# Who makes the low parts of the streamed weights: all but the first two chunks on VectorE

**Profiler page.** One profiled execution on the slowest core, in us unless ns is written; L12 is line 12 of the kernel. 1 busy time (PEld: TensorE's weight loads), 2 busy tenths in 40 slices (PEclk: granted clock), 3 DMA queues, 4 the chain that ended last, 5 costly groups with the idle time before them and its releaser, 6 DMA issues.

```text
span 493.3 us, 6442 instructions; the slowest of 8 cores (489.3 to 493.3 us)
## 1 busy us (share of the span) xinstructions
PE 445.1 (90%) x2428; PEld 376.4 (76%) x2428; DVE 341.5 (69%) x374; ACT 270.5 (55%) x371; POOL 122.2 (25%) x85
## 2 busy tenths in 40 slices
PE   0599989599979999999999999998779989999993
PEld 0487878377779878988799878996658868878882
DVE  1689499998861365364652445545887999998995
ACT  2776567669522343254341335245657968768573
POOL 1399722514100000030000010003242333424200
PEclk9779999979989999999999999999989999999998
DMA  8950699939801101072010311749989999999941
GB/s 172 336 194 8 189 258 308 333 121 277 270 1 49 44 36 44 2 202 98 1 43 1 86 43 44 209 116 302 323 300 256 307 326 331 333 329 324 329 148 44
DMA packets 25517, 88.01 MB, mean 178 GB/s; under 512 B 3600, under 2 KB 4112, under 8 KB 25488
## 3 DMA queue, kind: packets, MB, share of 16 engines
q1 hardware_dynamic: 25488, 87.60, 57.3%
HBM read 87.07 MB, written 0.52 MB: 178 GB/s over the span
## 4 chain that ended last, share of the span: by engine, by line
PE 66%; DVE 21%; ACT 5%; issue 4%; DMA 2%; SPq 0%; POOL 0%; POOLq 0%; ACTq 0%; DVEq 0%
PE banks L972 57%; DVE w_lo L752 14%; PE banks L998 4%; ACT w_hi L604 3%; PE banks L1132 2%; DMA x_tile<-in_x_dram 2%; PE banks L1107 1%; PE banks L1110 1%; DVE h_lo L752 1%; DVE b L825 1%; DVE x_tile L765 1%; DVE probs L867 0%; DVE gu L943 0%; ACT q L664 0%; DVE k L773 0%
## 5 line engine op out<-in xcount | busy, mean ns | idle before, releaser
L752 DVE TENSOR_TENSOR w_lo<-w_raw,w_hi 128x1024 fp32r<-128x1024 f32 x119 | 186.9, 1614 | 16.2 <-ACT w_hi L604 15.7
L604 ACT CAST w_hi<-w_raw 128x1024 fp32r<-128x1024 f32 x148 | 148.1, 1050 | 18.4 <-PE banks L972 16.1
L544 POOL TENSOR_TENSOR w_lo<-w_raw,w_hi 128x1024 fp32r<-128x1024 f32 x29 | 78.5, 2707 | 154.9 <-ACT w_hi L604 154.7
L972 PE MATMUL banks<-w_hi,h_hi 128*128 128x256 f32 (+1 forms) x304 | 93.7, 308 | 1.2 <-DVE k L773 1.2
L972 PE MATMUL banks<-w_lo,h_hi 128*128 128x256 f32 (+1 forms) x304 | 92.6, 305 | 0.0
L972 PE MATMUL banks<-w_hi,h_lo 128*128 128x256 f32 (+1 forms) x304 | 92.5, 304 | 0.0
L972 PEld LDWEIGHTS banks<-w_hi,h_hi 128*128 128x128 f32 x304 | 59.4, 195 | 3.8 <-DVE k L773 1.7
L972 PEld LDWEIGHTS banks<-w_lo,h_hi 128*128 128x128 f32 x304 | 59.5, 196 | 2.0
L972 PEld LDWEIGHTS banks<-w_hi,h_lo 128*128 128x128 f32 x304 | 59.3, 195 | 2.1
L972 PE MATMUL banks<-h_hi,w_hi 128*128 128x512 f32 x128 | 51.9, 406 | 1.9 <-DVE h_lo L752 1.4
L972 PE MATMUL banks<-h_hi,w_lo 128*128 128x512 f32 x128 | 50.9, 398 | 0.0
(11 more groups left out here) (188 smaller groups left out, 766.8 us busy)
## 6 DMA issues: line engine op xcount, KB each, us to landing
w_raw<-in_stream_dram SPq DMA_DIRECT2D x148, 512.0 KB, 9.2
x_tile<-in_x_dram SPq DMA_DIRECT2D x8, 512.0 KB, 13.5
gain_mix<-in_g_mix_dram SPq DMA_DIRECT2D x1, 512.0 KB, 8.4
pos_raw<-const_pos_dram SPq DMA_DIRECT2D x1, 512.0 KB, 14.2
distance<-const_distance_dram SPq DMA_DIRECT2D x1, 512.0 KB, 4.6
gate_f<-in_b_branch_gate_dram SPq DMA_DIRECT2D x1, 512.0 KB, 6.9
gate_a<-in_b_branch_gate_dram SPq DMA_DIRECT2D x1, 512.0 KB, 7.8
x_own<-in_x_dram SPq DMA_DIRECT2D x1, 512.0 KB, 5.2
```

What stands on the lines that cost most here:

```text
L544: nc.gpsimd.tensor_tensor(w_lo_buf[slot(i)][:], w_raw[slot(i)][:], w_hi_buf[i % HI_SLOTS][:].bitcast(F32), ALU.subtract)\
L604: nc.scalar.copy(w_hi_buf[i % HI_SLOTS][:], w_raw[slot(i)][:]).then_inc(w_hi, 1)
L752: return nc.vector.tensor_tensor(dst, src, hi.bitcast(F32), ALU.subtract)
L972: ins = nc.tensor.matmul(out_ap, a, b, start=first and q == 0, stop=last and q == 2)
```

**Starting point.**

| what | value |
|---|---|
| median of 3 runs | 493.95 us (493.35 to 530.81) |
| profiled execution, span of its slowest core | 493.3 us |
| TensorE matmul, busy | 445.1 us (90%) |
| VectorE, busy | 341.5 us (69%) |
| ScalarE, busy | 270.5 us (55%) |
| GpSimd, busy | 122.2 us (25%) |
| `w_lo` on VectorE, all | 119 chunks, 186.9 us, mean 1614 ns |
| `w_lo` on GpSimd, all | 29 chunks, 78.5 us, mean 2707 ns |
| chain that ended last | PE 66%; DVE 21%; ACT 5%; issue 4%; DMA 2% |
| of it, `w_lo` on VectorE | 14% |

**Task.**

```python
h = rmsnorm(x, g_mix)
u = h @ w_in                                  # fourier | q | k | v
y_f = fourier_mix(u_f) @ w_fourier_out        # 2-D DFT, real part
y_a = diff_attention(q, k, v, ...) @ w_attn_out
merged = gates[0] * y_f + gates[1] * y_a      # gates = sigmoid(h @ w_branch_gate + b)
x = x + merged @ w_o
h2 = rmsnorm(x, g_ffn)
x = x + (silu(h2 @ w_ffn_gate) * (h2 @ w_ffn_up)) @ w_ffn_down
h3 = rmsnorm(x, g_ple)
x = x + sigmoid(h3 @ w_ple_gate) * (p @ w_ple_proj)
return rmsnorm(x, g_final)
```

**Modification.** One condition is cut from the function that says which chunks are GpSimd's, and GpSimd's loop over the steps no longer makes chunks. The 27 chunks between go to VectorE, which makes them in the order of the stream; TensorE's waits follow, since they ask the same function.

```diff
-POOL_EVERY = 5
...
 def on_pool(j):
 
-    return j < len(BESIDE_NORM) or FIRST["Q", 0, 0] <= j < FIRST["PP", 0, 0] and j % POOL_EVERY == POOL_EVERY - 1
+    return j < len(BESIDE_NORM)
...
                     pool.wait_ge(r_sq, n + 1)
                     inverse_rms(r_rstd[:, n:n + 1], r_mean[:, n:n + 1], eps_col[:], r_inv)
-                if MAKES_CHUNKS[s]:
-                    own_los_until(USED[s] + HI_SLOTS)
```

**Outcome.** Run time went down by 2.7%.

With VectorE making all low parts but the first two the kernel took 480.68 us (median of 4 runs, 479.89 to 481.66) against 494.06 us before: a ratio of 0.9731, with a 95% interval of 0.9717 to 0.9746, or 13.4 us less. One run of before, at 530.81 us, and one of a later experiment, at 516.28 us, were disturbed and are left out of the ratios. Without the first of them the median of before is 493.95 us and the gain 13.3 us.

A forecast was written before the change was run, and what follows sets the result against it. Before and after the attention, VectorE and TensorE were taken to bound in turn, loads close behind. Hold-up of 8.5 us less 3.6 us given back won 4.9 us, gaps and clock 2 us: 494 - 7 = 487 us, range 481 to 492.5 us.

The forecast's parts named there:

- VectorE ends less busy: Whole kernel: 47.6 us of excess over the median low part goes away against 32.8 us added, some 15 us less busy.
- the hold-up on the chain, 8.5 us: On the chain, 10 VectorE low parts take 20.6 us where the median gives 12.1 us: 8.5 us of hold-up.
- three pieces of the chain: Chain pieces of 7.15, 4.42 and 9.04 us, holding 10 VectorE low parts, from which the hold-up was taken.
- the work given back, 3.6 us: On the chain, one GpSimd chunk falling to VectorE in each of three pieces costs 3.6 us, leaving 4.9 us won.
- the gaps and the clock: TensorE idle 6.9 us of 85 to 110 us and 5.6 us of 345 to 370 us, clocks 0.86 and 0.93: 2 us more.
- in the attention TensorE is busy all the time and nothing moves: In the attention, TensorE is always busy, so the change wins nothing there.
- the part behind the attention: After the attention, where chunks come fast, TensorE or the loads would bound next, where most of the remaining 15 us lies.
- The forecast of 517 us: Excess stays: VectorE's added chunks cost 18 us after 345 us, some 5 us earlier; slower by over 2% had chance 0.06.

**Why the prediction was wrong: the direction and the mechanism held, and the gain was sized at half.**

The prediction was 487 us with a range from 481 to 492.5 us; measured were 480.68 us, a gain of 13.4 us where 7 us were forecast.

**The main cause** of the gain is that GpSimd no longer holds up VectorE. With 13 GpSimd instructions that nobody waits for added to the kernel after, it took 501.1 us instead of 480.7 us, and VectorE's longest low part from 370 us on rose from 1.23 to 3.43 us. TensorE's clock is a part of the same gain, not a cause apart: the gaps that the hold-up made or lengthened were followed by stretches at 1.2 GHz.

**Right, in part by luck: VectorE ends less busy.** From the excess of the mean low part (1.614 us) over the median (1.214 us) the prediction had some 15 us less in spite of 27 more low parts, all of it in the low parts. VectorE's busy time went from 341.5 to 326.7 us, 14.8 us less, but only 11.9 us of that are low parts; the other 2.9 us are instructions the prediction didn't count.

**The step that failed: the hold-up on the chain, 8.5 us.** The prediction took it from three pieces of the chain with 10 VectorE low parts. The chain of before holds 22 pieces with 43 of them, 70.9 us or 14% of the span; among those left out are

```profile
82.03 4.23 DVE w_lo L752 x3
...
119.27 3.07 DVE w_lo L752 x2
...
356.18 6.14 DVE w_lo L752 x4
...
387.26 4.97 DVE w_lo L752 x3
...
399.04 4.48 DVE w_lo L752 x2
```

By the same working all 43 give 70.9 - 43 x 1.214 = 18.7 us of hold-up, an estimate. The runs bear out the larger size. From the first product with `ft_hi` (the output of the Fourier mixing), near 111 us, to the last with `x1t_hi` (the input of the feed-forward part), near 458 us, the prediction had one piece, 3.0 us of hold-up, and at most 2 us of gaps and clock. With the 27 low parts made by nobody at all this stretch was 13.0 to 15.8 us shorter than before, on all eight cores.

One of the three pieces was also put down to the wrong instruction. The two low parts from 94.6 us on stood beside GpSimd's share of `b_lo`, the low part of an operand of the Fourier mixing, which the change leaves with GpSimd. The timeline of before, core 4, and that of after, core 6:

```profile
94.55 4.51 DVE L752 TENSOR_TENSOR w_lo<-w_raw,w_hi 128x1024 fp32r<-128x1024 f32 x2
95.45 2.52 POOL L580 TENSOR_TENSOR b_lo<-b,b_hi 128x1024 fp32r<-128x1024 f32 x1 [3.37 <-ACT b_hi L709]
```

```profile
91.16 4.51 DVE L749 TENSOR_TENSOR w_lo<-w_raw,w_hi 128x1024 fp32r<-128x1024 f32 x2
92.06 2.52 POOL L579 TENSOR_TENSOR b_lo<-b,b_hi 128x1024 fp32r<-128x1024 f32 x1 [3.98 <-ACT b_hi L706]
```

On the chain of after the piece stays at 4.42 us, as long as it was, so its 2.0 us of the 8.5 us could not be won. Behind it TensorE still stands idle for 4.9 us on core 6 (5.6 us before), and its clock still falls near 97 us. Of the hold-up in the piece near 56 us a part stayed too: the kernel after has four low parts there in 6.08 us, 1.2 us over the median, beside GpSimd's `xs_lo`.

**Of about the right size: the work given back, 3.6 us.** The prediction charged three low parts that VectorE would make on the path. With the 27 made by nobody, the stretch from the first product with `ft_hi` to the first with `x1t_hi` is 4.2 to 5.0 us shorter on every core than with VectorE making them. Among the feed-forward products it is 84.5 us either way, so nothing was given back there: VectorE has slack (27.3 of 30 us busy from 400 to 430 us) and the added work lies in it. The time of the slowest core alone doesn't show this (0.9725 and 0.9731 of before).

**Too small as well: the gaps and the clock.** The prediction gave 2 us to TensorE's idle time and low clock together. Spare matmuls in the gaps of the kernel before, with the hold-up unchanged, won 3.5 us by themselves, 494.45 to 490.91 us. The change itself took the stretches at half clock between 90 and 370 us on core 6 from 13.6 us to 3.4 us, and shortened the gaps as well: that of the first head's second transposes went from 3.45 to 1.47 us.

**Wrong: "in the attention TensorE is busy all the time and nothing moves".** What the change moved there lies ahead of 150 us: the attention's first steps lie in the stretch from 125 to 150 us, where TensorE was busy 21.55 of 25 us at a clock of 0.93. Between the first and the last transposes of `probs` the kernel after needs 198.0 us instead of 201.5 us: 2.0 us is the shorter gap, and 1.5 us is the run of 168 matmuls behind it, 24.24 us before and 22.74 us after (core 4), which before began at half clock.

**Right in direction, small in size: the part behind the attention.** The prediction took the loads and TensorE to bound next, and they do. The chain of the kernel after in this stretch, slowest core (start us, us, what):

```profile
364.85 13.64 PE banks L969 x60
...
378.93 16.37 PE banks L969 x72
...
395.74 16.36 PE banks L969 x72
...
412.54 15.03 PE banks L969 x66
...
427.58 17.48 DMA w_raw<-in_stream_dram
```

TensorE carries the chain from 365 to 428 us almost without a break, and then a load. Still, 3.7 to 4.8 us came from the feed-forward stretch: its products took 84.5 us instead of 88.2 us on core 6, and with the change made only ahead of it the kernel took 485.5 us.

The forecast of 517 us, if the long low parts were not GpSimd's doing, did not come about, since they were, though not all of them its low parts'.

What stays open: how much of the 13.4 us is clock and how much is hold-up, as they overlap. The spare matmuls removed all the half-clock stretches between 90 and 370 us for 3.5 us; the change left one of 3.4 us, near 97 us, which speaks for somewhat less. But VectorE was still held up in that run, so a faster TensorE may have won less there than it could. No run separates the two within the kernel after. Open is also why the slowest core gained nothing when the 27 low parts were left out: in the one execution that was traced it waited 11.9 us for a load near 73 us.

**What to carry to other kernels.**

Before work is shared between VectorE and GpSimd, look at the spread of one VectorE instruction in the trace, not at its mean: a median of 1.21 us with a longest one of 3.43 us says that something holds it up. Then see, for each long one, what GpSimd does in the same microseconds: the one near 95 us stood beside an instruction that the change left alone, and stayed. The helper costs more here (1.87 us of VectorE for each GpSimd instruction) than the 1.22 us it takes off. When the hold-up is priced from the chain, add up all its pieces and not the longest few. The work given back costs something only where VectorE has no slack: some 5 us for the low parts ahead of the feed-forward products, nothing for the 13 within. Read this from every core and stretch, since the slowest core alone can hide it. And count the gaps of TensorE twice, once as idle time and once for the half-clock stretch that can follow them.

**What the runs showed of the hardware that I had not expected.**

Work that nobody waits for can lengthen a kernel by a good part of its own time: 13 GpSimd subtractions of 2.6 us each (median) made the kernel 20.4 us longer, 1.6 us apiece. The other way round, 51 matmuls whose results are overwritten made it 3.5 us shorter. In the trace of before, a gap of TensorE of 3.45 us, ending at 135.9 us on core 6, was followed by 3.4 us at a granted clock of 0.5 from 136.8 us on; with the gap filled to 0.44 us, or shortened to 1.47 us by the change, that stretch did not come. The Trainium skill, page "TensorE: Matmul & The Clock Gate", Part 1, says that the throttled state is the default and that activity releases it. On the second half the trace agrees: the clock was back at 1.00 near 140.4 us, while matmuls ran. The first half it doesn't bear out at its start, where the granted clock reads 1.00 from 0 to 8 us without a matmul and falls to 0.5 only after 17 us.
